# Row halves and column halves alternated in the small products of a two-block transformer kernel

### Which function is being tuned?

```python
# first block: recurrence over chunks of 64 tokens, 8 heads of 128 x 128
def step(state, xs):
    qo, ks, vs, dl = xs
    o = jnp.einsum('bhck,bhkv->bhcv', qo, state)
    state = dl[..., None] * state + jnp.einsum('bhck,bhcv->bhkv', ks, vs)
    return state, o

# first block: window attention, 16 heads of width 64 in blocks of 128; the mix
o = jnp.einsum('bnhgqk,bnkhd->bnqhgd', p.astype(v.dtype), vb)

# second block: the indexer, 16 heads of width 64; 128 queries against the keys up to them
logits = jnp.einsum('bqhd,bkd->bqhk', iqb, ik).astype(jnp.float32)
score = jnp.einsum('bqhk,bqh->bqk', jax.nn.relu(logits), iwb.astype(jnp.float32))
```

### What was edited?

The indexer scores four heads after half panels 33, 37, 41 and 45 in place of one after each of 33 to 48, as two pairs whose matmuls alternate between the row halves; ScalarE's relus are called for two heads at a time. The mixes of first attention alternate between the two heads, part by part. The state product of chunk 1 goes to columns 256 to 383 of bank 5; it no longer waits for the other two, and two waits guard bank 5, which also holds the scores of the recurrence.

```diff
+        def kv_sums(c):
+            return ps[:, (6, 5, 6)[c], (0, T, P)[c]:(P, T + P, T)[c]]
...
                 mm.then_inc(sem("hg_turned"), 1)
+                if h:
+                    pe.wait_ge(sem("hg_state"), 3 * h - 1)
                 for i in range(2):
                     mm = nc.tensor.matmul(ps[:, 5, i * P:(i + 1) * P], eb[:, e, i * P:(i + 1) * P],
...
             def hg_states(h):
                 pe.wait_ge(sem("hg_tok"), h + 1)
+                pe.wait_ge(sem("hg_att"), h + 1)
...
-                for c in (0, 2, 1):
+                for c in range(3):
                     r = half(c)
-                    if c == 1:
-                        pe.wait_ge(sem("hg_kv"), 2 * h + 1)
-                    mm = nc.tensor.matmul(ps[:, 6, c * P:(c + 1) * P], tok[r, h % 2, c // 2, :],
+                    mm = nc.tensor.matmul(kv_sums(c), tok[r, h % 2, c // 2, :],
                                           z[r, Z_HI + h, c // 2 * P:c // 2 * P + P], start=True, stop=True)
                     if c:
                         mm.then_inc(sem("hg_kv"), 1)
...
             def swa_mix(u):
...
-                for j, m in enumerate(heads):
-                    dst = ps[half(m), 6, 0:T]
-                    v = vt1[:, :, 64 * (g // 2):64 * (g // 2) + 64]
-                    w = pt1[:, 2 * (u % 2) + j, :]
-                    nc.tensor.matmul(dst[:, 0:P], v[:, 0, :], w[:, 0:P], start=True, stop=True)
-                    nc.tensor.matmul(dst[:, P:T], v[:, 0, :], w[:, P:2 * P], start=True, stop=False)
-                    mm = nc.tensor.matmul(dst[:, P:T], v[:, 1, :], w[:, 2 * P:3 * P], start=False, stop=True)
-                    mm.then_inc(SWA["mixed"], 1)
+                v = vt1[:, :, 64 * (g // 2):64 * (g // 2) + 64]
+                for part in range(3):
+                    for j, m in enumerate(heads):
+                        dst = ps[half(m), 6, (0, P, P)[part]:(P, T, T)[part]]
+                        w = pt1[:, 2 * (u % 2) + j, part * P:(part + 1) * P]
+                        mm = nc.tensor.matmul(dst, v[:, part // 2, :], w, start=part < 2, stop=part != 1)
+                        if part == 2:
+                            mm.then_inc(SWA["mixed"], 1)
...
-            def index_scores(i):
-                if i == 0:
+            def index_scores(f):
+                if f == 0:
                     pe.wait_ge(sem("rope_done"), 6)
                     pe.wait_ge(sem("v_ready"), 7)
                     pe.wait_ge(sem("keys_ready"), 2)
-                if i >= 4:
-                    pe.wait_ge(sem("idx_relu"), i - 3)
-                for qt in range(2):
-                    mm = nc.tensor.matmul(ps[:, 4 + i % 4, QT[qt]],
-                                          z[half(i), Z_IQ + i // 2, qt * P:(qt + 1) * P],
-                                          z[half(i), Z_IK, 0:KEYS[qt]], start=True, stop=True)
-                mm.then_inc(sem("idx_scored"), 1)
+                else:
+                    pe.wait_ge(sem("idx_relu"), 4 * f)
+                for j in range(2):
+                    for qt in range(2):
+                        for i in (4 * f + 2 * j, 4 * f + 2 * j + 1):
+                            mm = nc.tensor.matmul(ps[:, 4 + i % 4, QT[qt]],
+                                                  z[half(i), Z_IQ + i // 2, qt * P:(qt + 1) * P],
+                                                  z[half(i), Z_IK, 0:KEYS[qt]], start=True, stop=True)
+                            if qt:
+                                mm.then_inc(sem("idx_scored"), 1)
...
-                if 33 <= n < 49:
-                    index_scores(n - 33)
+                if n in (33, 37, 41, 45):
+                    index_scores((n - 33) // 4)
...
             def index_relu(i):
-                act.wait_ge(sem("idx_scored"), i + 1)
+                act.wait_ge(sem("idx_scored"), i // 2 * 2 + 2)
...
-                if 33 <= n < 49:
-                    index_relu(n - 33)
+                if 33 <= n < 49 and (n - 33) % 4 < 2:
+                    first = (n - 33) // 4 * 4 + (n - 33) % 4 * 2
+                    index_relu(first)
+                    index_relu(first + 1)
...
-                    kv = ps[:, 6, c * P:(c + 1) * P]
+                    kv = kv_sums(c)
```

### Where does the old version spend its time?

One profiled execution on the slowest core, in us unless ns is written; L12 is line 12 of the kernel. 1 busy time (PEld: TensorE's weight loads), 2 busy tenths in 40 slices (PEclk: granted clock), 3 DMA queues, 4 the chain that ended last, 5 costly groups with the idle time before them and its releaser, 6 DMA issues.

```text
span 2527.6 us, 33151 instructions
## 1 busy us (share of the span) xinstructions
PE 2493.5 (99%) x13297; PEld 2116.8 (84%) x13297; DVE 1779.8 (70%) x2426; ACT 1229.6 (49%) x1801; POOL 0.2 (0%) x4
## 2 busy tenths in 40 slices
PE   8999999999999999999999999999899999999998
PEld 7888877888888888888887899978788888888887
DVE  6556657577788788788888767676866556665555
ACT  6456446454544444443444444565544444443453
POOL 0000000000000000000000000000000000000000
PEclk9999999999999999999999999999999999999999
DMA  7555445888778879879788545456577667657554
GB/s 260 192 186 180 153 146 179 300 294 280 264 263 302 283 268 317 283 261 327 261 281 297 180 160 169 143 166 215 177 239 236 221 212 234 226 190 214 186 183 134
DMA packets 324537, 572.53 MB, mean 227 GB/s; under 512 B 28649, under 2 KB 124215, under 8 KB 323487
## 3 DMA queue, kind: packets, MB, share of 16 engines
q1 hardware_dynamic: 277484, 449.44, 53.8%
q10 hardware_dynamic: 46899, 120.97, 13.7%
HBM read 560.63 MB, written 8.60 MB: 225 GB/s over the span
## 4 chain that ended last, share of the span: by engine, by line
PE 94%; DVE 3%; ACT 1%; DMA 1%; issue 1%; ACTq 0%; DVEq 0%; SPq 0%
PE ps L484 28%; PE ps L513 14%; PE ps L488 14%; PE ps L514 14%; PE ps L515 14%; PE ps L1002 2%; PE ps L1003 2%; PE ps L1004 2%; DVE wl L1782 1%; DMA gate_at<-gate_spill 1%; ACT wh L1082 1%; PE ps L888 1%; PE ps L593 0%; PE ps L687 0%; DVE ts L1906 0%
## 5 line engine op out<-in xcount | busy, mean ns | idle before, releaser
L1782 DVE TENSOR_TENSOR wl<-raw,wh 128x1024 fp32r<-128x1024 f32 x856 | 1041.0, 1223 | 710.1 <-ACT wh L1082 707.4
L1082 ACT ACTIVATE wh<-raw 128x1024 fp32r<-128x1024 f32 x856 | 899.4, 1058 | 1083.9 <-PE ps L515 505.3
L484 PE MATMUL ps<-hs,wh 128*128 128x512 f32 (+1 forms) x3152 | 994.6, 397 | 1.1 <-DVE hs L1854 0.7
L488 PEld LDWEIGHTS ps<-hs,wl 128*128 128x128 f32 (+1 forms) x3152 | 592.9, 188 | 141.2
L488 PE MATMUL ps<-hs,wl 128*128 128x256 f32 (+1 forms) x3152 | 620.7, 278 | 0.0
L484 PEld LDWEIGHTS ps<-hs,wh 128*128 128x128 f32 (+1 forms) x3152 | 481.9, 189 | 3.2 <-issue 1.5
L513 PE MATMUL ps<-wh,ff 128*128 128x512 f32 x864 | 336.2, 389 | 0.0
L514 PE MATMUL ps<-wl,ff 128*128 128x512 f32 x864 | 336.1, 389 | 0.0
L515 PE MATMUL ps<-wh,ff 128*128 128x512 f32 x864 | 336.1, 389 | 0.0
L513 PE MATMUL ps<-wh,hs 128*128 128x512 f32 x640 | 257.2, 402 | 0.0
L515 PE MATMUL ps<-wh,hs 128*128 128x512 f32 x640 | 249.8, 390 | 0.0
(11 more groups left out here) (296 smaller groups left out, 1782.7 us busy)
## 6 DMA issues: line engine op xcount, KB each, us to landing
raw<-w_in SPq DMA_DIRECT2D x112, 1024.0 KB
raw<-w_down SPq DMA_DIRECT2D x108, 1024.0 KB
raw<-w_up SPq DMA_DIRECT2D x64, 1024.0 KB
ada_w<-w_ada ACTq DMA_DIRECT2D x96, 512.0 KB, 5.5
ada_more<-w_ada ACTq DMA_DIRECT2D x96, 512.0 KB, 6.4
raw<-w_gate SPq DMA_DIRECT2D x88, 512.0 KB
raw<-w_up SPq DMA_DIRECT2D x88, 512.0 KB
raw<-w_out SPq DMA_DIRECT2D x16, 1024.0 KB
```

What stands on the lines that cost most here:

```text
L484: nc.tensor.matmul(ps[0:m, b, :], wh[:, slot, w0:w0 + m], rhs(n, k), start=k == 0, stop=False)
L488: mm = nc.tensor.matmul(ps[0:m, b, 0:T], wl[:, slot, w0:w0 + m], rhs(n, k)[:, 0:T], start=False, stop=k == 4 * panels - 1)
L1082: nc.scalar.activation(wh[:, h % WH_SLOTS, :], raw[:, slot, HALF * q:HALF * (q + 1)], ACT.Copy).then_inc(wh_ready, 1)
L1782: nc.vector.tensor_tensor(wl[:, h % WH_SLOTS, :], raw[:, slot, HALF * q:HALF * (q + 1)], wh[:, h % WH_SLOTS, :], ALU.subtract).then_inc(wl ...
```

### What were the times without the change?

| | |
|---|---|
| time, median of 3 runs | 2529.32 us (2529.02 to 2529.37) |
| profiled execution, span | 2527.6 us |
| TensorE busy | 2493.5 us (99%) |
| VectorE busy | 1779.8 us (70%) |
| ScalarE busy | 1229.6 us (49%) |
| TensorE in the chain that ended last | 94% |
| granted TensorE clock | 9 tenths or more in all 40 slices |
| HBM traffic | 225 GB/s over the span |

### Did it help?

The kernel now needs 0.61% less time.

| | before | after |
|---|---|---|
| median of 4 runs | 2529.17 us (2528.85 to 2529.37) | 2513.66 us (2513.24 to 2514.08) |
| profiled execution, span | 2527.6 us | 2511.4 us |
| TensorE busy | 2493.5 us (99%) | 2479.0 us (99%) |
| VectorE / ScalarE busy | 1779.8 / 1229.6 us | 1779.7 / 1230.0 us |

The kernel is 15.5 us faster; the ratio of after to before is 0.9939, with a 95% interval of 0.9927 to 0.9951. TensorE loses 14.5 us of busy time at the same number of instructions (13297), while VectorE and ScalarE do the same work, and the chain is still TensorE's. The clock gave nothing: its mean is 0.995 of full speed, against 0.996 before, and one slice is at 8 tenths where all stood at 9 or more before.

The account below looks back on a forecast made before the run. TensorE was taken as the limit in all three places; index scores 9.8, recurrence 4.4 and mixes 1.2 us sum to 15.4 us, so 2529.3 us falls to 2513.9, forecast as 2514 us, range 2509 to 2520.

Parts of the forecast that it names:

- That every microsecond taken from TensorE comes off the end: Whole kernel: TensorE is the limit in all three places, so what its queue loses should come off the end; 15.4 us.
- The index scores, 9.8 us: Indexer: sixteen heads at 1.05 us (16.8 us) become four groups taking 7.0 us in all; 9.8 us saved.
- Alternating should bring a pair to 0.70 us: Indexer: row halves run at the same time, so four heads take 1.4 us plus 0.35 us for entry and exit.
- The recurrence, 4.4 us gross: State products: without the wait and with two halves side by side, 0.6 us instead of 1.18; 0.55 us less, eight times.
- The two new waits are met: Recurrence: VectorE's state work (279.86) and the mask (275.86) end ahead of L672 (281.77) and L687 (277.52).
- The mixes, 1.2 us: First attention: the second head starts 0.24 us behind the first; alternating takes 0.15 us of this lag, eight times.
- The strongest way to be not faster, that alternation breaks the overlap: Pairs run in series, mixes lose 3 us, grouping gives 3 us, recurrence 1 us: 2528.5 us; within 0.2% had chance 0.06.

### Why was the prediction right, and where two of its steps were not?

The main cause, first: the kernel is bound by TensorE (99% busy, with the chain of waits nearly all on it), and the change takes 15.6 us out of TensorE's own sequence, 9.8 us of it at the index scores, where two heads on the two row halves now run side by side and four heads share one entry into the halves. The measured gain is 15.5 us, to 2513.66 us; the forecast was 15.4 us, to 2514 us. With the indexer's part alone the kernel took 2519.23 us, 9.8 us under the 2528.99 us of the kernel before, timed beside it.

A length here is that from the start of the last large matmul ahead of a piece of small work to the start of the second large one behind it; net of the distance that these two have with nothing between (0.24 us at the indexer, 0.46 us elsewhere) where it says so. A float32 matmul is two passes in the trace.

- **That every microsecond taken from TensorE comes off the end: right, within 0.6 us.** The index part alone, the wait of the recurrence put back and the mixes put back moved the time by 9.8, 3.4 and 1.8 us, and the lengths in the traces had said 9.8, 4.0 and 1.8.
- **The index scores, 9.8 us: right, 9.8 us.** Two things bring it in about equal parts. One head took 1.04 us net, a pair placed alone 1.05 us, and a group of two pairs 1.70 us. From the last two, a pair streams for 0.65 us and going in and out costs 0.40 us (the forecast had 0.70 and 0.35 us); from the first, a head alone streams for 0.64 us as well. So the second head of each pair runs free (8 x 0.64 = 5.1 us), and twelve fewer entries save 12 x 0.40 = 4.8 us. Placing the pairs one by one gave back 1.6 us by the lengths, which is four entries.
- **"Alternating should bring a pair to 0.70 us": the size held, but alternation was not what brought it.** With the heads in runs of four passes on one half the whole kernel took 2514.18 us, against 2513.66 us. What mattered is that the other half's work stands close behind: with runs of eight passes a group took 2.70 us in place of 1.94 us, and the kernel 2516.80 us.
- **The recurrence, 4.4 us gross: right.** A head's state products take 0.64 us instead of 1.18 us. By the starts of their passes, 0.22 us of these 0.54 us are the standing at the wait, 0.10 us the start behind it, and 0.22 us the two passes that now run beside the other half. With the wait put back and the separate bank kept, every state block was back at its old length and the kernel took 2517.05 us. (The forecast expected 0.6 us and took 0.55 us off; from 1.18 us that would have been 0.58 us, or 4.6 us in all.)
- **"The two new waits are met": failed at one of the seven heads that wait for bank 5.** The prediction took one head for all. In the half panel where ScalarE copies two gate tiles first, its rounding of the next half panel comes late, VectorE's `wl` after it, and the update of the recurrence's state last. It was so before the change as well (the update began at 289.43), but the score matmuls that write bank 5 didn't wait for it. Now they do, because VectorE still has to read the state product of chunk 1 there: 0.36 us on the weight queue, and the scores take 1.51 us instead of 1.13 us. The rows of the changed kernel's timeline, VectorE and then the weight queue:

```profile
287.04 1.23 DVE L1792 TENSOR_TENSOR wl<-raw,wh 128x1024 fp32r<-128x1024 f32 x1 [3.81 <-ACT wh L1090]
288.18 0.28 DVE L2152 COPY st<-ps 128x128 f32<-128x128 f32 x1
288.50 0.73 DVE L2155 SCALAR_TENSOR_TENSOR st<-st,dl,ps 128x128 f32<-128x128 f32 x2
```

```profile
288.90 0.52 PEld L678 LDWEIGHTS ps<-ea,eb 128*128 128x128 f32 x4 [0.36 <-DVE st L2155]
```

The same of the kernel before, where the load does not wait:

```profile
289.43 0.28 DVE L2142 COPY st<-ps 128x128 f32<-128x128 f32 x1
290.29 0.53 PEld L672 LDWEIGHTS ps<-ea,eb 128*128 128x128 f32 x4
```

- **The mixes, 1.2 us: mis-sized, 2.1 us.** The prediction read from the first unit that the second head starts 0.24 us behind the first, and let alternation take 0.15 us of it. In the seven other units the lag was 0.28 us, and alternation takes all of it: 0.27 us in each of them (1.73 to 1.46 us) and 0.23 us in the first. About 0.3 us of it is lost again at the last turn of first attention, where TensorE now waits longer for VectorE; with the mixes alone put back that loss was gone, and the kernel took 2515.42 us. That the sum came out within 0.1 us is partly luck: the two missed steps, -0.4 us at the new wait and about +0.6 us net at the mixes, nearly cancelled in it.
- **The strongest way to be not faster, that alternation breaks the overlap: did not come about.** No group or mix ran longer alternated than in runs (a group 1.94 us against 2.05 us with runs of four passes and 2.70 us with runs of eight; a mix 1.46 us against 1.46 us with runs of four and 1.73 us with runs of six).

### What carries over to other kernels?

In these kernels, work on half the array ran beside work on the other half where the two stood within four passes of each other in program order: two index heads on the two row halves took 1.05 us net where one took 1.04 us, and in seven of the eight alternated mixes, on the two column halves, each pass of the second head began less than 0.01 us behind its counterpart in the first. All such pairs wrote different banks or different partitions, and no run tried them on the same. Alternating at every matmul is the simple way to be sure of the distance. Going from full-array to half-array matmuls and back cost time of its own (0.40 us at an index pair), so small blocks of one kind should be put together. A wait added for a shared bank has to be looked up at every one of its instances: here one of the seven, where VectorE came latest, cost 0.4 us.

### What did the runs show of the hardware?

- **Going to half-array matmuls and back cost about 0.4 us, and small full-array blocks of 128-column passes cost nothing beside their passes.** Six full-array passes of 128 columns (the turn and scores of a recurrence head, L673 and L678) between half panels took 1.13 - 0.46 = 0.67 us, which is six passes at 0.11 us. An index pair cost 0.40 us beyond its streaming. A mix took 1.46 - 0.46 = 1.00 us for six passes on each half, which is 0.34 us more than six times 0.11 us. No run shows what the engine does in that time.
- **The other half began when three passes of a run were still to begin, in runs of four, six and eight.** The first pass of the other half began directly behind the first pass of a run of four (0.013 us, the scores of first attention before the change), the third of a run of six (0.006 us, the mixes before) and the fifth of a run of eight (0.006 us, the kernel with runs of eight passes in the indexer). In these three it went by passes and not by time: the three that were left are two of 256 columns and one of 128 in the first and the last case, and three of 128 in the second, and the last of the three began 0.53 us behind the other half's first pass in the first case, 0.32 us in the second and 0.43 us in the last.
- **Matmuls of two halves started out of program order.** In the mixes before the change, the second head's first L752 has a record starting at 403.438, ahead of the second L753 of the first head, which comes earlier in the program and starts at 403.541. Those are two column halves. In the kernel with runs of eight passes the same shows for two row halves: the other half's first pass starts at 1475.206, ahead of the sixth of the run at 1475.309.
